# Time mix's chunked scan: paired directions on four array quadrants, another step order, padding on GpSimd

**Profile.** The page is one execution under the profiler, slowest core; times in us unless marked ns, Lnnn a source line. Parts: engine busy times, 40 slices in busy tenths (PEclk is TensorE's granted clock), DMA queues, the critical chain, the costliest instruction groups (busy, mean ns, idle before and its releaser), DMA issues. The chain is left out here.

```text
span 2630.8 us, 47726 instructions
## 1 busy us (share of the span) xinstructions
PE 2520.9 (96%) x20277; PEld 2086.0 (79%) x20277; DVE 1975.1 (75%) x2831; ACT 1532.5 (58%) x2229; POOL 175.8 (7%) x192
## 2 busy tenths in 40 slices
PE   8999999999997999999999999999999999999998
PEld 7779997688976667676676767666797999998998
DVE  7855539654445999898999999888586885677874
ACT  5634423422223778787877878786536654437653
POOL 0000000020001260000000000010010201010201
PEclk9989999999999999999999999999999999999999
DMA  7325543330032899999999999997454645444742
GB/s 201 105 65 161 176 161 87 97 96 4 4 112 82 308 388 371 374 376 378 372 367 379 370 374 374 374 367 284 122 164 129 195 148 177 137 143 144 207 137 97
DMA packets 264613, 565.86 MB, mean 215 GB/s; under 512 B 25996, under 2 KB 204356, under 8 KB 221260
## 3 DMA queue, kind: packets, MB, share of 16 engines
q1 hardware_dynamic: 257580, 547.02, 59.2%
q0 software_dynamic: 5248, 10.23, 1.3%
q10 hardware_dynamic: 1568, 5.51, 0.6%
HBM read 545.41 MB, written 11.53 MB: 212 GB/s over the span
## 5 line engine op out<-in xcount | busy, mean ns | idle before, releaser
L319 DVE TENSOR_TENSOR wl<-raw,wh 128x1024 fp32r<-128x1024 f32 (+1 forms) x610 | 741.8, 1223 | 270.6 <-ACT wh L310 254.7
L310 ACT ACTIVATE wh<-raw 128x1024 fp32r<-128x1024 f32 (+1 forms) x610 | 640.7, 1054 | 420.8 <-PE PS L163 405.3
L319 DVE TENSOR_TENSOR wl<-early,wh 128x1024 fp32r<-128x1024 f32 x384 | 467.2, 1232 | 49.7 <-ACT wh L310 31.8
L310 ACT ACTIVATE wh<-early 128x1024 fp32r<-128x1024 f32 x384 | 405.5, 1061 | 121.6 <-PE PS L163 103.7
L161 PE MATMUL PS<-wh,xe_h 128*96 128x512 f32 x896 | 356.2, 398 | 5.2 <-DVE wl L319 3.0
L162 PE MATMUL PS<-wl,xe_h 128*96 128x512 f32 x896 | 352.8, 394 | 0.0
L163 PE MATMUL PS<-wh,xe_l 128*96 128x512 f32 x896 | 352.7, 394 | 0.0
L161 PE MATMUL PS<-b_hn_h,wh 128*128 128x256 f32 (+1 forms) x1152 | 333.0, 289 | 1.4 <-DVE b_t L2887 0.8
L163 PE MATMUL PS<-b_hn_h,wl 128*128 128x256 f32 (+1 forms) x1152 | 327.1, 284 | 0.0
L162 PE MATMUL PS<-b_hn_l,wh 128*128 128x256 f32 (+1 forms) x1152 | 327.1, 284 | 0.0
L161 PEld LDWEIGHTS PS<-b_hn_h,wh 128*128 128x128 f32 (+1 forms) x1152 | 220.6, 192 | 5.7 <-issue 2.7
(11 more groups left out here) (495 smaller groups left out, 4912.4 us busy)
## 6 DMA issues: line engine op xcount, KB each, us to landing
early<-in_moe_in SPq DMA_DIRECT2D x128, 1024.0 KB, 6.8
raw<-in_moe_in SPq DMA_DIRECT2D x96, 1024.0 KB, 7.2
raw<-in_w_in SPq DMA_DIRECT2D x76, 1024.0 KB, 5.5
early<-in_moe_out SPq DMA_DIRECT2D x64, 1024.0 KB, 7.0
raw<-in_moe_out SPq DMA_DIRECT2D x48, 1024.0 KB, 6.1
raw<-in_attn_w_in SPq DMA_DIRECT2D x24, 512.0 KB, 5.5
raw<-in_rw_w_rkv SPq DMA_DIRECT2D x12, 1024.0 KB, 5.2
raw<-in_ffn_w_gate SPq DMA_DIRECT2D x11, 1024.0 KB, 5.2
```

Of the source, the lines that this page charges most:

```text
L310: act.e.activation(st.two(n)[0], st.raw(n), ACT.Copy).then_inc(*act.sig("hi", st.name, n, sem=f"hi_{st.name}"))
L319: dve.e.tensor_tensor(lo, st.raw(n), hi.bitcast(F32), SUB).then_inc(*dve.sig("lo", st.name, n, sem=f"lo_{st.name}"))
```

**Timings so far.**

- time, median of 3: 2629.68 us (2624.07 to 2630.7)
- profiled execution: 2632.66 us, span 2630.8 us
- PE, DVE, ACT, POOL busy in the span: 96%, 75%, 58%, 7%
- small matmuls of the scan (from the last of L1503's first wave to the last y): about 555 to 754 us of the span

**Computes.**

```python
def _wkv7_step(S, inp):
    r, w, k, v, kk, a = inp
    sa = jnp.einsum('bhvk,bhk->bhv', S, kk)
    S = S * w[:, :, None, :] - sa[..., None] * (kk * a)[:, :, None, :] + v[..., None] * k[:, :, None, :]
    y = jnp.einsum('bhvk,bhk->bhv', S, r)
    return S, y
...
    _, y_fwd = lax.scan(_wkv7_step, S0, (r_t, tm(decay[0]), tm(kd[0]), v_t, kk_t, tm(a[0])))
    _, y_bwd = lax.scan(_wkv7_step, S0, (r_t, tm(decay[1]), tm(kd[1]), v_t, kk_t, tm(a[1])), reverse=True)
    y = jnp.swapaxes(y_fwd + y_bwd, 0, 1)
```

**Patch.**

- Forward and backward group of a step are handled together. For the backward direction, token-indexed products are written to the other half of the partitions (`token`), so the four matmuls of one column of heads use four different 64 x 64 quadrants of the array. This holds for `first`, the masked products, the turned tiles, the state half of `res`, two of the three matmuls of `out`, and `grow`. `upd`, `level`, `forward` and `back` keep the two quadrants.
- `res` and `out` write a first matmul for all of a bank, signal, and wait for that signal before the others add to it.
- The product `akp` of step s + 1 is computed in step s, behind `res` (`ahead`); the rest of `pre` follows `grow`. V is turned once for each group (ten times, five before).
- Each `solve` of a later wave is one piece at the end of a step (before: three pieces between the parts of the steps); `back` moves behind `forward` and the steps' other work.
- Padding of waves 1 and 2 goes from ScalarE to GpSimd.

```diff
-    def scan_order(first, forward, solve, back, level, pre, res, upd, out, grow):
+    def scan_order(first, forward, solve, back, level, ahead, pre, res, upd, out, grow):
 
         def levels(w):
             for l in range(2):
                 for part in range(3 - l):
                     for g in WAVES[w]:
                         level(g, l, part)
-        for g in WAVES[1]:
-            first(g)
-        for g in range(2):
-            pre(g)
+        for s in (2, 3):
+            first(s)
+        ahead(0)
+        pre(0)
         back(0)
         levels(0)
         for s in range(NCH):
-            both_ = (2 * s, 2 * s + 1)
-            for g in both_:
-                res(g)
+            res(s)
+            if s + 1 < NCH:
+                ahead(s + 1)
             if s == 0:
                 forward(1)
-            elif s < 3:
-                back(s)
             if s == 1:
-                for g in WAVES[2]:
-                    first(g)
-            for g in both_:
+                first(4)
+            for g in PAIRS[s]:
                 upd(g)
+            out(s)
+            if s + 1 < NCH:
+                grow(s)
+                pre(s + 1)
             if s == 0:
-                solve(1, 0)
-            elif s == 1:
+                solve(1)
+            if s == 1:
                 forward(2)
-            for g in both_:
...
+                back(1)
                 levels(1)
             if s == 2:
+                solve(2)
+            if s == 3:
+                back(2)
                 levels(2)
 
...
@@ -1067,18 +1057,27 @@
             pe.wait_ge(pe.at(*before))
             return b
 
-        def first(g):
-            d, ci = groups[g]
-            t = slice(ci * CH, ci * CH + CB_)
-            a_, b_ = (BE[0], KE[0]) if d == 0 else (KE[1], BE[1])
-            pe.wait_ge(pe.at("prep", d, "be"))
-            pe.wait_ge(pe.at("prep", d, "ke"))
-            b = take("first", g)
-            for h in range(16):
-                p, f = half(h)
-                x = e.matmul(PS[p:p + CB_, b, f * CB_:(f + 1) * CB_], a_[p:p + 64, f, t], b_[p:p + 64, f, t], start=True,
-                             stop=True)
-            x.then_inc(*pe.sig("scan_mm", "first", g))
+        def token(d, x):
+            return 64 * (x ^ d)
+
+        def both_of(s):
+            return [(g, *groups[g]) for g in PAIRS[s]]
+
+        def first(s):
+            for d in range(2):
+                pe.wait_ge(pe.at("prep", d, "be"))
+                pe.wait_ge(pe.at("prep", d, "ke"))
+            bs = [take("first", g) for g in PAIRS[s]]
+            for f in range(KC):
+                for (g, d, ci), b in zip(both_of(s), bs):
+                    t = slice(ci * CH, ci * CH + CB_)
+                    a_, b_ = (BE[0], KE[0]) if d == 0 else (KE[1], BE[1])
+                    for x in range(2):
+                        p, q_ = 64 * x, token(d, x)
+                        m = e.matmul(PS[q_:q_ + CB_, b, f * CB_:(f + 1) * CB_], a_[p:p + 64, f, t], b_[p:p + 64, f, t],
+                                     start=True, stop=True)
+                    if f == KC - 1:
+                        m.then_inc(*pe.sig("scan_mm", "first", g))
 
         def forward(w):
             gs = WAVES[w]
@@ -1136,41 +1135,69 @@
                 else:
                     product("level.xu", g, l, lhsT=w, rhs=xu)
 
-        def pre(g):
...
+        def masked(s, nm, a_, b_):
+            bs = [take(nm, g) for g in PAIRS[s]]
+            for f in range(KC):
+                for (g, d, ci), b in zip(both_of(s), bs):
+                    t = slice(ci * CH, ci * CH + CB_)
+                    for x in range(2):
+                        p, q_ = 64 * x, token(d, x)
+                        m = e.matmul(PS[q_:q_ + CB_, b, f * CB_:(f + 1) * CB_], a_[d][p:p + 64, f, t], b_[d][p:p + 64, f, t],
+                                     start=True, stop=True)
+                    if f == KC - 1:
+                        m.then_inc(*pe.sig("scan_mm", nm, g))
+
+        def by_token(s, nm, src):
+            bs = [take(nm, g) for g in PAIRS[s]]
+            for f in range(KC):
+                for (g, d, ci), b in zip(both_of(s), bs):
+                    t = slice(ci * CH, ci * CH + CB_)
+                    for x in range(2):
+                        p, q_ = 64 * x, token(d, x)
+                        m = e.matmul(PS[q_:q_ + CB_, b, f * 64:(f + 1) * 64], src[d][p:p + 64, f, t],
+                                     ident[p:p + 64, p:p + 64], start=True, stop=True)
+                    if f == KC - 1:
+                        m.then_inc(*pe.sig("scan_mm", nm, g))
+
+        def ahead(s):
+            for d in range(2):
+                pe.wait_ge(pe.at("prep", d, "ka"))
+            masked(s, "akp", KA, KE)
+
+        def pre(s):
+            for d in range(2):
+                pe.wait_ge(pe.at("prep", d, "re"))
+            by_token(s, "vt", (rw_v, rw_v))
+            masked(s, "arp", KA, RE)
+            if s + 1 < NCH:
+                by_token(s, "kt", KA)
+            masked(s, "abq", BE, RE)
+            if s + 1 < NCH:
+                by_token(s, "bt", BE)
+
+        def res(s):
+            for g, d, ci in both_of(s):
+                pe.wait_ge(pe.at("akp", g))
+                pe.wait_ge(pe.at("vt", g))
+                pe.wait_ge(pe.at("state", g))
+            bs = [take("res", g) for g in PAIRS[s]]
+            for (g, d, ci), b in list(zip(both_of(s), bs))[::-1]:
+                for f in range(KC):
+                    for x in range(2):
+                        q_ = token(d, x)
+                        m = e.matmul(PS[q_:q_ + CB_, b, f * 64:(f + 1) * 64], AKP[d][q_:q_ + CH, f, :],
+                                     VT[d][q_:q_ + CH, f, :], start=f == 0, stop=False, skip_group_check=True)
+                m.then_inc(*pe.sig("scan_mm", "res.begun", g))
+            pe.wait_ge(pe.at("scan_mm", "res.begun", 2 * s + 1))
+            for f in range(KC):
+                for (g, d, ci), b in zip(both_of(s), bs):
+                    t = slice(ci * CH, ci * CH + CB_)
+                    for x in range(2):
+                        p, q_ = 64 * x, token(d, x)
+                        m = e.matmul(PS[q_:q_ + CB_, b, f * 64:(f + 1) * 64], KE[d][p:p + 64, f, t], sm[d][p:p + 64, f, :],
+                                     start=False, stop=True, skip_group_check=True)
+                    if f == KC - 1:
+                        m.then_inc(*pe.sig("scan_mm", "res", g))
 
         def upd(g):
             pe.wait_ge(pe.at("res", g))
@@ -1182,39 +1209,61 @@
                              start=True, stop=True)
             x.then_inc(*pe.sig("scan_mm", "upd", g))
 
-        def out(g):
...
+        def out(s):
+            bs = [take("y", g) for g in PAIRS[s]]
+            for (g, d, ci), b in list(zip(both_of(s), bs))[::-1]:
+                t = slice(ci * CH, ci * CH + CH)
+                for f in range(KC):
+                    for x in range(2):
+                        p = 64 * x
+                        m = e.matmul(PS[p:p + 64, b, f * 64:f * 64 + CH], sm[d][p:p + 64, f, :], RE[d][p:p + 64, f, t],
+                                     start=f == 0, stop=False, skip_group_check=True)
+                m.then_inc(*pe.sig("scan_mm", "y.begun", g))
+            pe.wait_ge(pe.at("scan_mm", "y.begun", 2 * s + 1))
+            for g in PAIRS[s]:
+                pe.wait_ge(pe.at("upd", g))
+                pe.wait_ge(pe.at("arp", g))
+                pe.wait_ge(pe.at("abq", g))
+            for f in range(KC):
+                for (g, d, ci), b in zip(both_of(s), bs):
+                    for x in range(2):
+                        p, q_ = 64 * x, slice(token(d, x), token(d, x) + CH)
+                        e.matmul(PS[p:p + 64, b, f * 64:f * 64 + CH], VT[d][q_, f, :], ARP[d][q_, f, 0:CH], start=False,
+                                 stop=False, skip_group_check=True)
+                for (g, d, ci), b in zip(both_of(s), bs):
+                    for x in range(2):
+                        p, q_ = 64 * x, slice(token(d, x), token(d, x) + CH)
+                        m = e.matmul(PS[p:p + 64, b, f * 64:f * 64 + CH], RU[d][q_, f, :], ABQ[d][q_, f, 0:CH], start=False,
+                                     stop=True, skip_group_check=True)
+                    if f == KC - 1:
+                        m.then_inc(*pe.sig("scan_mm", "y", g))
+
+        def grow(s):
+            for g in PAIRS[s]:
+                pe.wait_ge(pe.at("bt", g))
+            bs = [take("grown", g) for g in PAIRS[s]]
+            for f in range(KC):
+                for (g, d, ci), b in zip(both_of(s), bs):
+                    for x in range(2):
+                        p, q_ = 64 * x, slice(token(d, x), token(d, x) + CH)
+                        e.matmul(PS[p:p + 64, b, f * 64:(f + 1) * 64], KT[d][q_, f, :], VT[d][q_, f, :], start=f == 0,
+                                 stop=False, skip_group_check=True)
+                for (g, d, ci), b in zip(both_of(s), bs):
```

(158 more changed lines are left out.)

**Estimate beforehand.** The prediction took TensorE to bound the scan: 23 us saved by four quadrants, plus 4 of returned waits, minus 7 of new costs, gives 20 us less. It forecast 2610 us, range 2586 to 2631.

**Outcome.** New time over old: 1.0048, so close to no change.

The changed kernel takes 2643.04 us (median of 6, 2638.08 to 2645.24), the kernel before 2629.51 us (median of 6). The ratio is 1.0048, with a 95% interval of 1.0035 to 1.0061: 13 us slower. The profiled execution took 2640.36 us, with a span of 2638.5 us.

A forecast was written before the change was run, and what follows sets the result against it.

The forecast's parts named there:

- TensorE sets the pace of the scan: In the scan TensorE is busy 38.4 of 40 us at full clock, VectorE only 28.0, so TensorE sets the pace.
- Four quadrants are 1.4 times as fast: Scan batches: 103 cost 91 us before; 108 on four quadrants, at an estimated factor 1.4, cost 68, 23 less.
- the prediction's price: Scan: a batch of 16 small matmuls costs 0.83 to 0.94 us of the critical path, say 0.88.
- The guess that weight loads of the same rows queue: Scan on four quadrants: such loads may still queue, so the factor, between 1 and 2, was taken as 1.4.
- The new order returns 4 us of waits and costs 7: Scan: earlier akp, moved padding and later back return about 4 us; signals, undivided solves and unhidden copies cost about 7.
- One of the named reasons: Scan: undivided solves hold VectorE while TensorE runs out of banks, part of about 7 us of costs.
- Turning V five times more costs 4.4 us: Scan: the 5 added turned batches cost 4.4 us if quadrants that share rows take turns.
- Nothing behind the scan can give a gain back: Behind the scan: transfers start only with the last y, so nothing there can give back the 20 us.
- If quadrants that share rows take turns: Rival, scan: no overlap; added batches 4.4 us, signals and undivided solves some 5 more, about 2639 us; slower had chance 0.12.

**Why the prediction was wrong: a faster array waits for its instructions.**

**The main cause.** In the scan TensorE gets its instructions in blocks of 256, which are 64 of these fp32 products, and where it runs short one block comes every 3.6 to 4.0 us. In the changed kernel's trace each such stretch holds 127 or 128 matmul records, while TensorE works for 1.94 to 3.30 us of it and waits for the rest. With the same order put back on two quadrants, TensorE had 31 us more work, its waits for "issue" (for nothing that the profile shows) went from 30.9 to 3.0 us, and the time stayed (ratio to the kernel before 1.0066, interval 1.0044 to 1.0088, against 1.0048, 1.0035 to 1.0061). With one instruction pair for each product instead of two, which rounds the operands, the kernel took 2560.18 us, 83 us below the change, and a block then held 128 products and still lasted 3.6 to 3.7 us. So four quadrants can't pay here; fewer instructions do. The 13 us that the change loses on top go with its step order and the extra turns of V, as far as the runs part them (below). The Trainium skill, page "Runtime: NRT & Kernel Launch", section "Instruction fetch mechanics", says that an engine's instructions are refilled in 16 KiB blocks of 256; the trace agrees (16,384 bytes, 128 pairs of records). The same section says that the fetch is mostly hidden, since instructions are dispatched more slowly than they arrive; these traces show otherwise for TensorE on small tiles, by waits of up to 2.0 us for each block.

**TensorE sets the pace of the scan, since it is busy in 38.4 of 40 us.** The row was right; what was made of it is the step that failed, that a faster array would shorten the scan by what it saves. A batch of 16 products came every 0.83 to 0.94 us, 52 to 59 ns a product, and was priced as array time alone. A second limit, the supply of 56 to 63 ns a product, lay right beside it and was left out of the sum and of the rivals. The trace of the kernel before shows it: instruction transfers 3.5 to 3.9 us apart, and in the level batches stops of 0.23 to 0.50 us, 3.75 to 4.0 us apart, with 127 or 128 matmul records between them. A busy share of 96% can't tell the two limits apart.

**Four quadrants are 1.4 times as fast, which takes 23 us off.** The factor was too small, and the gain wasn't realized. The windows view of the changed kernel, of the state half of `res` in the first step alone:

```profile
588.50:589.45 0.95, 0.95 (x64) 0.95 (x64) 1.00 0.00 0
```

The same batches in the new order on two quadrants:

```profile
590.24:592.02 1.78, 1.78 (x63) 1.78 (x64) 1.00 0.04 9
```

64 records (63 of them begin in the second window), 32 products, took 0.95 us at full clock instead of 1.78 (the prediction's price, at the mean of 0.88 us for 16, was 1.76 us): 1.9 times as fast. The guess that weight loads of the same rows queue has no support. The Trainium skill, page "TensorEngine Tiling (Array Packing)", section "Key Properties", says that tiles can load weights and multiply in parallel, and this row agrees. TensorE's busy time fell by 34.6 us in the scan, more than forecast. Its idle time rose by the same 34.6 us.

**The new order returns 4 us of waits and costs 7.** The sign was right and the size too small: with four quadrants in the order of before, the kernel took 2633.35 us, about 10 us less than the change (2 to 17 by the ends of the intervals), its own interval reaching from no change to 0.3% above the kernel before. One of the named reasons fell, since cutting the solves in pieces again left the time at 2644.43 us. Another place shows in the traces: `back`, now right behind `forward`, waits 2.8 us for the PSUM banks that VectorE still reads, with either number of quadrants, and not in the order of before, where it waits 0.8 to 2.0 us for ScalarE; that is a small part of the 10 us, and the rest stays open.

**Turning V five times more costs 4.4 us, if nothing overlaps.** It probably costs more. On two quadrants and in the new order, with V turned five times instead of ten the ratio went from 1.0066 to 1.0015, about 13 us (5 to 22 by the ends of the intervals). Their 320 instructions are 1.25 blocks, 4.7 us by the supply alone, at the low end of that. In that order V's turn stands between the growth of the state and the next `res`; that this is why it costs more was only argued.

**Nothing behind the scan can give a gain back.** In the profiled executions the last y is stored at 754.6 us before and 754.5 us after, and all of the 7.7 us by which the span is longer lies behind it. There TensorE's clock stands at half for 65 us in the changed kernel's trace and for 48 us in that of before (between 755 and 2600 us); the 17 us at half rate would be 8.5 us. The first rows of the experts, ScalarE's timeline of before and then of after, show two such stretches at work, 2.9 us and then 5.2 us late:

```profile
855.93 0.60 ACT L1980 ACTIVATE G<-PS 96x512 f32<-96x512 f32 x1 [2.21 <-PE PS L1896]
...
869.52 0.59 ACT L2056 ACTIVATE hid<-PS 96x512 f32<-96x512 f32 x1
```

```profile
858.85 0.59 ACT L2041 ACTIVATE G<-PS 96x512 f32<-96x512 f32 x1 [2.19 <-PE PS L1957]
...
874.76 0.60 ACT L2117 ACTIVATE hid<-PS 96x512 f32<-96x512 f32 x1
```

The other profiled executions agree, one of each kernel: on two quadrants it takes 5.9 us longer from the last y to the end than in the kernel before (1882.1 us, 1876.2), with 10 us more at half clock; with four quadrants in the order of before 11.8 us longer, with 24 us more. So in the profiled executions the loss behind the scan is about what the clock there costs. The mean of a whole run hides it (0.978 to 0.982 on two quadrants, 0.978 to 0.984 in the kernel before, 0.973 to 0.977 in the change), as the two-quadrant kernel had 10 us less at half clock up to 755 us and 10 us more behind. Why the clock falls for longer in code that didn't change stays open, and no experiment isolates it.

**If quadrants that share rows take turns, 2639 us.** The time is near what was measured, and the mechanism isn't: the quadrants did not take turns.

What stays open is how the 13 us split. The missing gain is explained. That the time is longer, and not the same, goes with the new order and with the extra turns of V: without the first the ratio was 1.0012 (0.9997 to 1.0027), without the second, on two quadrants, 1.0015 (1.0004 to 1.0026). The intervals don't tell whether the two prices simply add up, and why they show behind the scan in the profiled execution, not in it, is not known. The padding on GpSimd was in all of these versions and was not tested alone; by the first of these ratios it costs little.

**What to carry to other kernels.**

Where small matmuls run back to back, divide the time of a stretch by its instructions before asking for a faster array. If TensorE gets through 256 instructions in about the time between two instruction transfers, only fewer instructions help: fewer passes for each product, products not done twice, or larger tiles (the last was not tried here). "Issue" waits at even distances, with the same number of records between them whatever the line and the clock, are the sign of it.

**What the runs showed of the hardware.**

- TensorE's instruction blocks come one at a time, 3.6 to 4.0 us apart in the stretches shown where it runs short, with 127 or 128 matmul records to a block; the next transfer starts 1.0 to 1.3 us after TensorE resumes. At half clock (0.55 in the stretch at 612.58 us, 0.50 with one pass for each product) the block takes as long, 3.82 and 3.63 us.
- Four 64 x 64 quadrants of fp32 products ran 1.9 times as fast as two while instructions lasted (0.95 us instead of 1.78 for 32 products).
- The scan with one pass for each product ran at a mean granted clock of 0.61 and still ended 75 us sooner.
- Most waits on a semaphore that were set before a matmul became part of its weight load: of 636 written ones, 94 showed as instructions of their own.
